# One decoder step with retention, differential attention and an RWKV-7 scan: the even and the odd heads of the scan on the two partition halves

## The diff under test

Even heads go to partitions 0 to 63 and odd heads to 64 to 127, so that both chunks of a tile lie side by side in the free axis. Every group of eight 64x64 products alternates between the two halves, the state is kept once, and right side and output have a PSUM bank for each chunk. The first term of the right side is made ahead. ScalarE copies the output with a sum, squares it with a sum, and centres it during the scan. The output stage works by channel: it spreads the bonus with TensorE, normalizes, turns, and applies scale, bias, bonus and gate; the gate products and its copies are transposed. The projections ahead of the scan are regrouped: decay and a-rate run in pairs of 64 rows, the down-projection in four column groups, and the sum for the bonus is dropped there. The diff is cut to the new code, with the lines taken out shown where they are short.

```diff
+                    for ct in range(HP):
+                        if ct:
+                            pe.wait_ge(up_read, (1, 2, 4)[ct - 1])
+                        for half in range(2):
+                            for x in range(2):
+                                rows_ = slice(64 * x, 64 * (x + 1))
+                                if half == 0 and ct >= 2 and x:
+                                    pe.wait_ge(up_read, 2 * ct - 1)
+                                t = mm(pb[4 * half + up_bank(ct, x)][:, 0:TH], w_up2[rows_, ct * P:(ct + 1) * P],
+                                       wdad[rows_, half * TH:(half + 1) * TH])
+                                if half:
+                                    t.then_inc(up_made, 1)
...
-                            t = mm(pair(1)[half][0:32], w_vd[:, k, :], v_[:, k, half * TH:(half + 1) * TH],
-                                   start=(k == 0), stop=(k == HP - 1))
+                            t = mm(pair(1)[half][32 * k:32 * (k + 1)], w_vd[:, k, :], v_[:, k, half * TH:(half + 1) * TH])
                     t.then_inc(up_made, 1)
                     pe.wait_ge(kk_scaled, 4)
                     for ct in range(HP):
                         pe.wait_ge(up_read, 10 + max(0, ct - 1))
-                        up_tile(ct, w_vu, slice(0, 32), vdn, ct)
-                    pe.wait_ge(dve_for_pe, c["pe_from_dve"].next())
-                    for m in range(5):
-                        r = P if m < MT else DEC
-                        for hp in range(HP):
-                            t = mm(pb[5][0:r, m * 8 + hp * 2:m * 8 + hp * 2 + 2], y3[:, hp, m * P:m * P + r], C("pair"))
-                    t.then_inc(pe_for_dve, 1)
-                    pe.wait_ge(dve_for_pe, c["pe_from_dve"].next())
+                        up_tile(ct, w_vu, vdn, ct)
+                    pe.wait_ge(dve_for_pe, c["pe_from_dve"].next(2))
...
+            ytok = at(x_raw, 0, NC, HP, DC)
+            vtok = at(arena, 15600, NC, HP, DC)
+            btok = at(arena, 0, NC, HP, DC)
+            ktok = at(h_upper[1], 0, NC, HP, DC)
...
+            squares = at(ring[0], 2560, 2, HP, DC)
+            rhs_bank, out_bank = [at(pb[2], 0, HP, DC), at(pb[5], 0, HP, DC)], [at(pb[3], 0, HP, DC), at(pb[7], 0, HP, DC)]
+            u_bank, update_bank = at(pb[1], 0, 2, HP, DC), at(pb[0], 0, 2, HP, DC)
...
+                    def products(left, right, m, bank):
+                        for cc in range(2):
+                            tk = slice((2 * m + cc) * CH, (2 * m + cc + 1) * CH)
+                            for hp in range(HP):
+                                for gs in half_of:
+                                    t = mm(at(pb[bank], 0, 2, HP, CH)[gs, cc, hp], left[gs, hp, tk], right[gs, hp, tk])
+                        return t
+                    def head_products(out, left, right, start=True, first=False):
                         for hp in range(HP):
+                            for gs in half_of:
+                                t = mm(out[gs, hp], left[gs, hp], right[gs, hp], start=(start or (first and hp == 0)), stop=start)
+                        return t
...
                         pe.wait_ge(ka_masked, m + 1)
+                        head_products(rhs_bank[1], m_ka[:, 1], vtok[:, 2 * m + 1], start=False, first=True)
                         pe.wait_ge(kr_masked, m + 1)
+                        pe.wait_ge(y_added, 12 * m + 11)
+                        t = head_products(rhs_bank[0], m_ka[:, 0], vtok[:, 2 * m], start=False, first=True)
+                        if m == 0:
+                            t.then_inc(rhs_made, 1)
                         for cc in range(2):
                             n = 2 * m + cc
+                            tk = slice(n * CH, (n + 1) * CH)
                             if n:
                                 pe.wait_ge(state_done, n)
+                                head_products(rhs_bank[cc], z2[:, :, tk], st, start=False).then_inc(rhs_made, 1)
+                            def start_out():
+                                head_products(out_bank[cc], m_kr[:, cc], vtok[:, n], start=False, first=True)
+                                if n:
+                                    head_products(out_bank[cc], r_[:, :, tk], st, start=False).then_inc(state_read, 1)
+                            if cc == 0:
+                                for half in range(2):
+                                    head_products(update_bank[:, half], ktok[:, 2 * m + half], vtok[:, 2 * m + half],
+                                                  start=False, first=(half == 0))
+                            else:
+                                start_out()
                             pe.wait_ge(rhs_copied, n + 1)
+                            head_products(u_bank[:, cc], xt[:, cc], rhs1[:, cc]).then_inc(u_made, 1)
+                            if cc == 0:
+                                pe.wait_ge(y_added, 12 * (m + 1))
+                                start_out()
+                            elif m + 1 < MT:
+                                products(z1, r_, m + 1, 6).then_inc(br_made, 1)
                             pe.wait_ge(u_copied, n + 1)
+                            head_products(update_bank[:, cc], btok[:, n], uu[:, cc], start=False).then_inc(update_made, 1)
+                            head_products(out_bank[cc], m_br[:, cc], uu[:, cc], start=False).then_inc(out_made, 1)
+                            if cc == 0 and m + 1 < MT:
+                                products(z1, z2, m + 1, 4).then_inc(ba_made, 1)
...
-                            V.tensor_copy(rhs1[r], pb[2][r]).then_inc(rhs_copied, 1)
+                            V.tensor_copy(rhs1[:, cc], rhs_bank[cc]).then_inc(rhs_copied, 1)
                             v.wait_ge(u_made, n + 1)
-                            V.tensor_copy(uu[r], pb[1][r]).then_inc(u_copied, 1)
-                            if m + 1 < MT and cc == 0:
+                            V.tensor_copy(uu[:, cc], u_bank[:, cc]).then_inc(u_copied, 1)
+                            if m + 1 < MT and cc == 1:
                                 v.wait_ge(ba_made, m + 2)
                                 mask(m_ba, 0, 4).then_inc(ba_masked, 1)
-                            v.wait_ge(state_read, n + 1)
                             v.wait_ge(update_made, n + 1)
-                            dv(V.tensor_tensor(stn, stc, at(pb[0], 0, HP, DC), add))
-                            for g in range(2):
-                                gs = lower[g]
-                                t = V.tensor_tensor(stb[gs, :, gs], stn[gs], bc(dend[gs, :, n], [DC, HP, DC], 2), mult)
-                            t.then_inc(state_done, 1)
-                            dv(V.tensor_tensor(stc, stn, bc(dend[:, :, n], [P, HP, DC], 2), mult))
-                    V.sem_inc(dve_for_pe, 1)
+                            dv(V.tensor_tensor(st_sum, st, update_bank[:, cc], add))
+                            if n:
+                                v.wait_ge(state_read, n)
+                            V.tensor_tensor(st, st_sum, bc(dend[:, :, n], [P, HP, DC], 2), mult).then_inc(state_done, 1)
...
+                        s.wait_ge(out_copied, first + n)
+                        cols = slice(first * HP, (first + n) * HP)
+                        c["act"](S.activation(y_mean[:, cols], y_sum[:, cols], ACT.Copy, scale=-1.0 / DC))
+                        for k in range(first, first + n):
+                            for hp in range(HP):
+                                i = k * HP + hp
+                                t = S.activation(squares[:, k % 2, hp], ytok[:, k, hp], ACT.Square, bias=y_mean[:, i:i + 1],
+                                                 accum_out=y_var[:, i:i + 1])
+                        return t
+                    def centre(first, n):
+                        for k in range(first, first + n):
+                            for hp in range(HP):
+                                i = k * HP + hp
+                                t = S.activation(ytok[:, k, hp], ytok[:, k, hp], ACT.Identity, bias=y_mean[:, i:i + 1])
+                        t.then_inc(stats_done, 1)
                     for m in range(MT):
+                        for cc in range(2):
+                            s.wait_ge(x_made, 2 * m + cc + 1)
+                            S.activation(xm[:, cc], at(pb[cc], 0, HP, CH), ACT.Copy).then_inc(x_copied, 1)
+                        if m:
+                            statistics(2 * m - 2, 2)
+                            centre(2 * m - 2, 2)
                         for n in range(2 * m, 2 * m + 2):
                             s.wait_ge(out_made, n + 1)
+                            for hp in range(HP):
+                                i = n * HP + hp
+                                t = S.activation(ytok[:, n, hp], out_bank[n % 2][:, hp], ACT.Copy, accum_out=y_sum[:, i:i + 1])
+                            t.then_inc(out_copied, 1)
+                            if n == NC - 2:
+                                statistics(n, 1)
```

(118 more changed lines are left out.)

262 lines of the change are left out of this document (78 added, 184 removed).

## The computation

```python
def rwkv7_scan(r, w, k, v, a_vec, b_vec, s0):
    def step(S, inp):
        rt, wt, kt, vt, at, bt = inp
        sa = jnp.einsum('bhij,bhj->bhi', S, at)
        S = S * wt[:, :, None, :] + sa[..., None] * bt[:, :, None, :] + vt[..., None] * kt[:, :, None, :]
        return S, jnp.einsum('bhij,bhj->bhi', S, rt)
...
        w = -jax.nn.softplus(-(p['w0'][l] + jnp.tanh(wd) @ p['w_decay_up'][l]).astype(f32)) - 0.5
        vgate = jax.nn.sigmoid(p['v0'][l - 1] + (vc @ p['w_v_down'][l - 1]) @ p['w_v_up'][l - 1])
        a = jax.nn.sigmoid((p['a0'][l] + ad @ p['w_a_up'][l]).astype(f32))
        gg = jax.nn.sigmoid(gd) @ p['w_g_up'][l]
...
        yc, s_rwkv = rwkv7_scan(r_h, decay.reshape(hs), k_h, v_h, -kk, kk * a_h, rwkv_s0[l].astype(f32))
        mu_c = jnp.mean(yc, axis=-1, keepdims=True)
        var_c = jnp.mean(jnp.square(yc - mu_c), axis=-1, keepdims=True)
        yc = ((yc - mu_c) * lax.rsqrt(var_c + LNX_EPS)).reshape(B, L, W_C) * p['lnx_g'][l] + p['lnx_b'][l]
        yc = yc + (jnp.sum(r_h * k_h * p['r_k'][l].astype(f32), axis=-1, keepdims=True) * v_h).reshape(B, L, W_C)
        yc = yc.astype(dt) * gg
```

## Baseline

| | before |
|---|---|
| time, median of 3 | 3055.73 us |
| profiled execution, its time | 3055.24 us |
| its span in the profile | 3053.4 us |
| mean granted TensorE clock | 0.895 |
| busy: PE, DVE, ACT | 2675.8, 1466.5, 828.7 us |
| granted clock, 716 to 745 us and 745 to 786 us (projections ahead of the scan) | 0.50, 0.62 |
| granted clock, 786 to 834 us (decode tokens, turns) | 0.54 |
| granted clock, 834 to 994 us (scan of the first layer) | 0.92 |
| granted clock, 992 to 1024 us (output stage) | 0.50 |

### One profiled run, no edit

How to read it: one execution, slowest core, us unless ns; L and a number is a source line. 1 busy time by engine, 2 the same in 40 slices (tenths; PEclk the granted TensorE clock), 3 DMA queues, 4 the chain that set the end, 5 groups by cost and what they waited for, 6 DMA issues and landing times. The chain is left out here.

```text
span 3053.4 us, 52943 instructions
## 1 busy us (share of the span) xinstructions
PE 2675.8 (88%) x22778; PEld 2336.9 (77%) x22778; DVE 1466.5 (48%) x2077; ACT 828.7 (27%) x1232; POOL 164.0 (5%) x102
## 2 busy tenths in 40 slices
PE   5988888997698898999979879798958979799998
PEld 3777665895587698999956767577936859799998
DVE  4253256434755765334351632734366566633343
ACT  1311224223310332333232112332241114232331
POOL 0021010300000000000000210112000000000000
PEclk8987899996599799999989879889956979899999
DMA  7222245711000442222341331655010015322223
GB/s 290 69 66 78 88 166 191 224 45 53 15 3 4 144 161 76 91 84 84 138 150 35 87 117 46 232 183 178 21 48 15 3 45 181 111 84 83 84 83 139
DMA packets 216308, 305.14 MB, mean 100 GB/s; under 512 B 28021, under 2 KB 97191, under 8 KB 214786
## 3 DMA queue, kind: packets, MB, share of 16 engines
q1 hardware_dynamic: 216066, 301.67, 29.6%
HBM read 266.49 MB, written 35.14 MB: 99 GB/s over the span
## 5 line engine op out<-in xcount | busy, mean ns | idle before, releaser
L381 PE MATMUL pb<-h_high,f_high 128*128 128x260 f32 x1984 | 400.9, 283 | 4.9 <-DVEq L2641 4.9
L381 PE MATMUL pb<-h_low,f_high 128*128 128x260 f32 x1984 | 398.1, 282 | 0.0
L381 PE MATMUL pb<-h_high,f_low 128*128 128x260 f32 x1920 | 387.2, 283 | 0.0
L556 DVE TENSOR_TENSOR w_low<-ring,w_high 128x2048 fp32r<-128x2048 f32 x66 | 151.3, 2292 | 379.2 <-ACT w_high L548 377.8
L381 PEld LDWEIGHTS pb<-h_high,f_high 128*128 128x128 f32 x1984 | 305.7, 188 | 5.3 <-issue 5.3
L381 PEld LDWEIGHTS pb<-h_low,f_high 128*128 128x128 f32 x1984 | 307.1, 189 | 0.0
L556 DVE TENSOR_TENSOR f_low<-ring,f_high 128x2048 fp32r<-128x2048 f32 x60 | 137.6, 2293 | 337.1 <-ACT h_high L550 212.8
L381 PEld LDWEIGHTS pb<-h_high,f_low 128*128 128x128 f32 x1920 | 294.0, 188 | 0.0
L763 POOL TENSOR_TENSOR g_low<-yT,g_high 128x512 fp32r<-128x512 f32 x96 | 161.8, 1691 | 1942.6 <-ACT g_high L759 1942.6
L548 ACT ACTIVATE f_high<-ring 128x2048 fp32r<-128x2048 f32 x62 | 118.8, 1916 | 350.9 <-PE pb L381 326.5
L381 PE MATMUL pb<-arena 64*64 64x64 f32 (+4 forms) x2320 | 190.8, 302 | 23.7 <-DVE arena L987 9.4
(11 more groups left out here) (368 smaller groups left out, 4631.6 us busy)
## 6 DMA issues: line engine op xcount, KB each, us to landing
ring<-in_w_ff_dram SPq DMA_DIRECT2D x32, 2048.0 KB, 8.0
ring<-in_w_in_dram SPq DMA_DIRECT2D x20, 2048.0 KB, 8.9
ring<-in_w_ada_dram SPq DMA_DIRECT2D x18, 2048.0 KB, 8.4
yT<-in_w_in_dram SPq DMA_DIRECT2D x96, 256.0 KB, 3.5
arena<-in_w_ada_dram SPq DMA_DIRECT2D x9, 2048.0 KB
gate_spill_dram<-yT SPq DMA_DIRECT2D x48, 260.0 KB, 4.1
arena<-gate_spill_dram SPq DMA_DIRECT2D x12, 1040.0 KB, 5.3
arena<-in_cache_k_diff_dram SPq DMA_DIRECT2D x32, 256.0 KB, 3.0
```

What stands on the lines that cost most here:

```text
L381: return PE.matmul(out, lhsT, rhs, start=start, stop=stop, skip_group_check=True)
L556: t = V.tensor_tensor(ws[n % 2][1], ring[slot][:, u * 2048:(u + 1) * 2048], ws[n % 2][0].bitcast(F32), sub)
```

## Expected

The prediction saw a chain of small steps handed between TensorE and VectorE as the bound where the change acts. Chunks 54, projections 16 and output stage 4 made 74 us saved: 2980 us, range 2950 to 3012 us.

## Timing with the edit

New time over old: 0.9636, so faster.

The kernel after takes 2945.57 us (median of 4 runs, 2937.62 to 2946.71), the kernel before 3055.81 us in the runs beside it: a ratio of 0.9636 [0.9617, 0.9655]. It is faster than any time in the forecast range of 2950 to 3012 us.

What follows compares the result with a forecast made beforehand.

Steps and rivals of the forecast that it cites:

- the chunks of the scan: Scan, two chunks of each tile: a pair falls from 16.6 to about 10 us, 54 us over four tiles and two layers.
- the projections ahead of it: Ahead of the scan: bonus sum dropped, shorter gate wait, paired decay and a-rate; 8 us a layer, 16 us in all.
- the output stage: Behind the scan: VectorE loses long passes, TensorE becomes the bound at half clock; 3 us a layer gained, 1 lost, 4 in all.
- the shorter groups: Chunks: groups of eight products alternate between halves, 0.63 us instead of 1.11, for u, output and update.
- the smaller copies: Chunks: copies become 128x256 at 0.42 us instead of 64x512 at 0.68 us.
- the first right side made ahead: Start of the chunks: the first right side is ready when the inverse is, saving about 2.3 us.
- the forecast's own 8 us for the spread: Output stage: the bonus spread joins the gate products on TensorE, half as many columns, some 8 us at half clock.
- no gain: Levels of the inverse in the scan, 20.7 us a tile: products and order are kept, so no gain expected.
- the forecast's three terms: Ahead of the scan: most of the 4.33 us bonus wait, some 3 us at the gate of v, perhaps 3 from paired projections.
- The way to the other side: Scan: ScalarE's sums delay its copy of x, chunks gain nothing, output stage 10 us longer a layer; about 3065 us; slower: 0.04.
- the 1 us counted: Before the output stage: ScalarE's tail was counted as a loss of 1 us a layer.

## Looking back

### Why the time fell, and why the forecast fell short of it

The forecast was 2980 us (2950 to 3012), by 54 us from the chunks of the scan, 16 from the projections ahead of it and 4 from the output stage. Measured were 2945.57 us instead of 3055.81, 4.4 us below the range; the direction was right.

**The main cause: products on the two partition halves run beside each other.** The pair of chunks went from 16.6 to 9.24 us, 59.5 us over four tiles and two layers (the four pairs of a layer sum to 66.5 and 36.8 us), more than half of the 109.3 us that the span lost. With the chunk products of the kernel after all put on the lower half, at the same count, in the same order and with the same VectorE steps (the odd heads' products left out, the even heads' made twice), a pair takes 16.23 us, a group of eight products 0.93 us instead of 0.47, and the kernel 2997.38 us (ratio 0.9834 instead of 0.9636). That puts back 7.0 of the 7.4 us of a pair, with the granted clock at 1.00 in the pair each time. The Trainium skill ("TensorEngine Tiling (Array Packing)", Key Properties) says that different tiles of the array can load weights and multiply in parallel; the trace agrees, with 0.47 against 0.93 us.

**The chunks: right mechanism, near size.** The forecast put a pair at 10 us, by the shorter groups, the smaller copies and the first right side made ahead. It is 9.24 us, 59.5 us in all instead of 54. The first right side is copied 0.98 us behind the inverse instead of 2.31, so 1.3 us were saved there and not the 2.3 that were counted. The order of the groups is worth 1.4 us a tile (a tile takes 30.37 us with the old order and alternating halves, 29.01 with the new one), and VectorE's shorter steps about 1 us (a second copy of right side and u cost 1.07 us). These don't add up with the 7.0 us to the 7.4 of a pair: TensorE is busy without a gap, so presumably each of them hides in part behind the others.

**The output stage: the step that failed.** The forecast held that TensorE becomes the bound there, with some 30 us of work at half clock, so that the stage would be about as long as before, 3 us a layer gained and 1 lost. It gained 10.8 us a layer, from 36.8 to 26.0. Before, TensorE's work in the stage took 24.75 us (19.69 for the gate products, 5.06 for the turns) and the rest was waiting, 6.65 us of it for VectorE's passes by token; after, the work takes 19.3 us, and the wait for the passes is gone. So half of the gain, 5.4 us, is waiting that went away, most of it the passes, and that was foreseen. The other half is TensorE's own work: it got the bonus spread, and turns of more products, and still became shorter, because the granted clock came up from 0.50 (1.2 GHz) to 1.00 (2.4 GHz) some 4 us after the stage's first product. With the gate products put first and the spread behind them, two gate tiles ran 9.35 us at 0.50 (two behind the turns, at 1.00, 5.14 us), the clock rose only under the spread, and the stage took 32.86 us instead of 26.03. So the gain in passes was seen, and the clock was taken over from the old stage, whose TensorE work was other work. The 30 us were moreover too few for half clock: by the 9.35 us, by the 1.97 us that 16 turn products take at a clock near 0.5 ahead of the scan, and by the forecast's own 8 us for the spread it would be some 35 us (an estimate), and the stage would have grown. The Trainium skill ("TensorE: Matmul & The Clock Gate", Part 1: The HAM clock gate) says that the clock knows a half and a full rate and follows how busy TensorE has been; the two levels agree with 0.50 and 1.00 here, but the old gate products kept TensorE busy from 992 to 1008 us at 0.50, so a busy engine in the records was not enough here to foretell the level. Why the gate products leave the clock low and the spread brings it up was not tried and stays open. These 21.6 us over two layers, where 4 were counted, are half of the miss of 35 us.

**The levels: "no gain" was wrong, and again by the clock.** They fell from 85.7 to 81.1 us a layer, 9.4 us in all: 3.3 us a layer in the last tile (23.06 to 19.77 us) and 1 us in each of the two middle tiles (20.74 to 19.77), while the first took 0.5 us longer. The count of products stayed, as the forecast said, but the granted clock did not: before the change it fell to 0.50 at the head of a tile (876 to 878 us in the second, 952 to 956 us in the last), and after the change it stays at 1.00 from the second tile on. In the last tile ScalarE also made the bonus of two blocks of tokens ahead of its copy of the inverse; in the kernel before, with that bonus moved behind the copies and nothing else, the clock stays at 1.00 in the last tile and its levels take 19.25 us, while the middle tiles keep the 0.50 and their 20.75 us. The forecast looked at a middle tile and took it for all four. What lets the clock fall stays open.

**Projections: the sum was right, its terms were not.** 9.0 us a layer were gained where 8 were counted (the forecast's three terms, most of 4.33 us, 3 and 3, add up to nearer 10). The paired projections of decay and a-rate gave 4.6 us where 3 were counted: VectorE's wait for them fell from 10.53 to 5.94 us, and the granted clock, 0.50 there before (716 to 745 us), was 0.72 over most of these products after (717 to 727 us), which the runs don't separate from the pairing. The gate of v gave 1.7 us (5.18 to 3.51) where 3 were counted, and the bonus sum 2.7 us: its wait of 4.33 us is gone, but a wait of 2.10 us for ScalarE has come in. That these come to 9.0 is partly luck.

**Not foreseen: decode tokens and turns cost 2.5 us more a layer.** The forecast had no term for them. Each turn of a tile is now 16 products of 64x64, 1.97 us at a clock near 0.5, where four turns of 128x128 took 1.11 us, and a decode step takes 4.33 us instead of 4.08.

**The way to the other side didn't come about.** The forecast feared that ScalarE's many small sums would hold up its copies of the inverse. They don't: VectorE and TensorE go through the chunks at TensorE's pace. Their price is the tail behind the last tile: the output stage's first product comes 4.6 us behind the last copy of the state, 0.5 us later than before, which is half of the 1 us counted.

The sum of what was missed: output stage 17.6 us, levels 9.4, chunks 5.5, projections 2, less 5 for the decode tokens, and some 5.7 us in stages that the change doesn't touch, 35 us in all.

### What to carry to other kernels

Where small products bound a chain, lay independent ones (here even and odd heads) on different partition halves and issue them alternately: a group of eight 64x64 products fell from 0.93 to 0.47 us, and the state and its copies use all partitions besides. When a stage gets other TensorE work, don't price it at the old stage's granted clock: read the clock in short windows of the trace, look for what ran just before it rose, and try such work first in the stage; here the spread ahead of the gate products was worth 6.8 us a layer. Work whose products stay can change its time too, when the clock at its head changes: 1 us a tile here. Look at the first and the last tile of a loop as well as at a middle one before you call a part unchanged.

### What the runs showed of the hardware

- The halves overlap even when a group runs all of one half first: with four even and then four odd products, groups followed at 0.58 us instead of 0.47, since the odd products of one group ran beside the even ones of the next. Only products that all use one half cost 0.93 us.
- TensorE can be busy without a break and stay at half clock: 9.35 us of gate products at the head of the stage, and 19.69 us of them in the kernel before, at 0.50 all the while. The spread at the head of the stage in the kernel after starts at 948.14 us, and the clock is at 1.00 from 952 us on; behind the gate products it starts at 962.83 us, and the clock is at 1.00 from 968 us on.
- The clock can fall within a chain that looks nearly unbroken. At the head of a middle tile of the scan TensorE waited 1.92 us before the change and the clock then fell to 0.50 (0.50 from 876 to 878 us); after it, it waited 1.31 us and the clock stayed at 1.00. The wait alone doesn't foretell it: with the bonus moved behind the copies in the kernel before, the last tile has the same wait of 1.92 us, and the clock stayed at 1.00.
- A ScalarE activation with a sum leaves a second record behind it. ScalarE's timeline at the end of the scan:

```profile
938.09 0.22 ACT L2259 ACTIVATE xT<-pb 128x64 f32<-128x64 f32 x1 [16.37 <-PE pb L387]
938.21 0.19 ACT L2259 ACTIVATION_READ_ACCUMULATOR xT<-pb 128x1 f32 x1
938.30 0.21 ACT L2259 ACTIVATE xT<-pb 128x64 f32<-128x64 f32 x1
```

Copy and reading of the sum together take 0.21 us (938.09 to 938.30), of which the copy takes 0.12 to the start of the reading.
